# Row maxima of a head's two attention maps, by one instruction instead of two

## What was changed

For a differential head with a key width of at most 1024, the two `tensor_reduce` over the maps' scores become one over a three-dimensional view of the four banks, with two results per row. It waits for the second map's scores and raises `max_done` by two when it ends. For that, map 0 of a differential head always gets the first half of the banks and map 1 the second; other units take the half that the unit before them didn't. `region_free` waits for the last users of the halves that a unit needs. The wider heads (1040) and the selective heads keep their single maxima.

```diff
+        halves = []
+        for n, (kind, _, _, c) in enumerate(units):
+            halves.append(0 if kind == "diff" and c == 0 or wide(n) or not n else 1 - halves[-1])
+
         def region(n):
-            return 0 if wide(n) else (n % 2) * 1024
+            return halves[n] * 1024
+
+        def halves_of(n):
+            return {0, 1} if wide(n) else {halves[n]}
...
             def region_free(n):
-                consumed(n - 2)
-                if wide(n) or (n and wide(n - 1)):
-                    consumed(n - 1)
+                need, x = halves_of(n), n - 1
+                while need and x >= 0:
+                    if need & halves_of(x):
+                        consumed(x)
+                        need = need - halves_of(x)
+                    x -= 1
...
+            def maxima(m, hd):
+
+                both = head_units(m, hd)
+                k = k_no[both[0]]
+                dve.wait_ge(s_done, both[1] + 1)
+                if k >= NS:
+                    old = units[softmaxes[k - NS]]
+                    dve.wait_ge(o_read, out_no[(old[1], old[2])] + 1)
+                nc.vector.tensor_reduce(stat[:, k % NS:k % NS + 2, 1],
+                                        ps_s[:].rearrange("p (c w) -> p c w", c=2)[:, :, 0:width(m)],
+                                        AX.X, ALU.max, negate=True).then_inc(max_done, 2)
...
                 if i < len(steps):
                     m, hd = steps[i]
-                    for n in head_units(m, hd):
-                        maximum(n)
+                    if hd < 4 and width(m) <= 1024:
+                        maxima(m, hd)
+                    else:
+                        for n in head_units(m, hd):
+                            maximum(n)
```

## What the kernel has to compute

```python
s = jnp.einsum('bqhcd,bshcd->bhcqs', qc, kc2).astype(f32) * DC ** -0.5   # c: the two maps
p = jax.nn.softmax(jnp.where(mask, s, -jnp.inf), axis=-1)
a = p[:, :, 0] - lam * p[:, :, 1]
oc = jnp.einsum('bhqs,bshe->bqhe', a.astype(vc.dtype), vc)
```

## Where the time went without the edit

| | |
|---|---|
| time, median of 3 | 3836.71 us (3832.46 to 3844.99) |
| profiled execution, its own time | 3844.95 us |
| its span | 3843.3 us |
| mean granted clock of TensorE | 0.922 |
| busy share, PE / DVE / ACT / POOL | 88% / 50% / 30% / 25% |
| row maxima (L2625) | 108 instructions, from 2232.1 to 2874.0 us |
| DVE / ACT / PE busy from 2400 to 2500 us | 90.25 / 71.34 / 74.41 us |
| DVE / ACT / PE busy from 2500 to 2590 us | 83.23 / 62.34 / 63.85 us |

### Its profile

How to read it: one execution, slowest core, us unless ns; L and a number is a source line. 1 busy time by engine, 2 the same in 40 slices (tenths; PEclk the granted TensorE clock), 3 DMA queues, 4 the chain that set the end, 5 groups by cost and what they waited for, 6 DMA issues and landing times. The chain is left out here.

```text
span 3843.3 us, 51876 instructions
## 1 busy us (share of the span) xinstructions
PE 3380.1 (88%) x18171; PEld 2781.1 (72%) x18171; DVE 1919.4 (50%) x3309; ACT 1150.3 (30%) x2082; POOL 962.1 (25%) x922
## 2 busy tenths in 40 slices
PE   4988899977899999999799757774898899999998
PEld 2766676656799999888677523542467799999886
DVE  3255542224755555354445567998224755554353
ACT  3222222223411111243322245773354311111332
POOL 0000000002344444333111221121343344443342
PEclk7999999988999999999899766887899899999999
DMA  2110111104311111355211124463335311111454
GB/s 90 33 31 26 34 34 34 34 12 132 127 50 44 44 47 41 117 159 167 71 64 44 35 73 133 154 224 133 92 102 163 102 44 48 45 44 38 151 168 132
DMA packets 156853, 318.40 MB, mean 83 GB/s; under 512 B 24757, under 2 KB 77030, under 8 KB 156666
## 3 DMA queue, kind: packets, MB, share of 16 engines
q1 hardware_dynamic: 132218, 261.22, 21.7%
q0 software_dynamic: 16384, 44.06, 3.5%
q10 hardware_dynamic: 8064, 10.77, 0.9%
HBM read 287.49 MB, written 28.47 MB: 82 GB/s over the span
## 5 line engine op out<-in xcount | busy, mean ns | idle before, releaser
L226 PE MATMUL ps_up<-h,up_w 128*128 128x384 f32 (+1 forms) x6336 | 1043.7, 327 | 16.8 <-POOL up_w L1388 16.2
L226 PEld LDWEIGHTS ps_up<-h,up_w 128*128 128x128 f32 x6336 | 1040.5, 190 | 18.1 <-issue 17.9
L1386 POOL TENSOR_TENSOR up_w<-up_w,f_one 128x1024 fp32r<-128x1024 f32 x84 | 201.2, 2396 | 544.1 <-PE ps_up L226 529.9
L57 PE MATMUL d_psy<-d_w,d_l 128*128 128x512 f32 x780 | 304.0, 390 | 0.0
L59 PE MATMUL d_psy<-d_w,d_l 128*128 128x512 f32 x780 | 303.5, 389 | 0.0
L58 PE MATMUL d_psy<-d_w,d_l 128*128 128x512 f32 x780 | 303.5, 389 | 0.0
L846 PE MATMUL r_psp<-h_t,r_w 128*128 128x384 f32 (+1 forms) x768 | 256.3, 490 | 29.9 <-ACT r_q L1034 20.5
L850 PE MATMUL r_psp<-r_w,h_t 128*128 128x256 f32 (+1 forms) x1152 | 265.8, 384 | 0.0
L419 POOL CAST r_l<-mix_t 128x384 fp32r<-128x384 f32 (+1 forms) x24 | 13.9, 580 | 950.1 <-issue 898.0
L846 PEld LDWEIGHTS r_psp<-h_t,r_w 128*128 128x128 f32 x768 | 149.7, 200 | 121.7 <-ACT r_q L1034 22.4
L850 PEld LDWEIGHTS r_psp<-r_w,h_t 128*128 128x128 f32 (+1 forms) x1152 | 205.5, 183 | 36.9 <-issue 0.3
(11 more groups left out here) (461 smaller groups left out, 5686.6 us busy)
## 6 DMA issues: line engine op xcount, KB each, us to landing
up_w<-in_w_up SPq DMA_DIRECT2D x88, 512.0 KB, 3.5
down_stage<-in_w_down SPq DMA_DIRECT2D x68, 512.0 KB, 3.7
d_w<-in_w_down SPq DMA_DIRECT2D x64, 512.0 KB, 3.6
r_w<-in_w_rec SPq DMA_DIRECT2D x16, 1024.0 KB, 6.0
a_ring<-in_pool_ck POOLq DMA_DIRECT2D x64, 256.0 KB, 4.7
a_ring<-in_pool_ck SPq DMA_DIRECT2D x64, 256.0 KB, 4.5
a_ring<-in_pool_cv SPq DMA_DIRECT2D x64, 256.0 KB, 4.6
a_ring<-in_pool_cv POOLq DMA_DIRECT2D x64, 256.0 KB, 4.8
```

The lines of the kernel that those rows point to most:

```text
L57: pe.matmul(out, lhs[0], rhs[0], start=first, stop=False)
L226: mm = pe.matmul(out, w2[:, two, i // 2, k, :], h[i % 2][:, k], start=(n == 0), stop=(n == PARTS - 1))
L1386: nc.gpsimd.tensor_tensor(w2[:, two, 0], w_sb[:], one[:].unsqueeze(1).to_broadcast([P, KD, P]), ALU.mult).then_inc(high_done, 1)
```

## Forecast, written ahead of the run

VectorE was taken to set the pace, with ScalarE almost level. Later decisions cost 10.4 us, 8 after the discount, plus 1 through TensorE, less 2 saved: 7 us slower, 3844 us, range 3834 to 3853.

## Timing with the edit

The kernel needs nearly the same time, 0.29% more.

The changed kernel takes 3852.66 us (median of 15 runs, 3846.92 to 3859.05). Beside it the kernel before took 3842.97 us (median of 15, 3832.46 to 3848.63), so the three runs that the forecast started from lay low. The ratio is 1.0029 with a 95% interval of 1.0021 to 1.0037: slower by 9.7 us.

What follows compares the result with a forecast made beforehand.

Steps and rivals of the forecast that it cites:

- the discount for steps in which ScalarE starts late anyway: In about one step of four, a table load or sample exponential already delays ScalarE's exponentials: 10.4 us of loss becomes 8.
- Slower, through ScalarE's order: First exponential waits for both maps, 0.95 us later at width 896; decision 0.7 us later; net 7 us slower, 0.2%.
- The likeliest case: Whole kernel: a time within 0.3% of before, chance 0.70; slower by over 0.3% had 0.25, faster 0.05.
- The loss per width: Loss per head at widths 1024, 896, 768, 640, 512: 0.9, 0.7, 0.55, 0.35, 0.1 us; four heads each, 10.4 us.
- The steps of widths 128, 256 and 384 only save: At these narrow widths the merged maxima were to bring only the saving and no loss.
- The saving of 0.06 us a step: VectorE saves the fixed part of one instruction, 0.06 us in each of 32 steps, 2 us in all.
- 1 us more through TensorE's part scores: Where TensorE's part scores wait for the first exponential and VectorE then for the next scores: about 1 us added.
- The new halves ask for the same waits: The new halves of the banks add no waits, since a head waits for both halves anyway.

## Review

### Why the prediction missed the size of the loss, and where it was right

The main cause, shown: with one instruction for both maps, ScalarE's first exponential of a head starts only when both maxima are done, 0.94 us later at width 896. Everything behind it on ScalarE, its three counts for the bit search last, is late by the same, and VectorE waits for those counts before it can decide the bit: 14.8 us in all instead of 2.8. With that wait alone put into the old kernel, two single maxima and the old halves of the banks, the time rose by 13.9 us (ratio 1.0041) and the counts were waited for 15.0 us. The search stretch, from the first to the last of the 31 decisions, is 355.17 us in the old kernel and 362.78 in the changed one, 7.6 us more. With ScalarE's counts cut to 128 columns in both kernels it was only 0.9 us longer in the changed one.

The forecast of 3844 us lay 8.7 us under the measured 3852.66. Of these, 6.3 us are the starting time: the forecast stood on 3836.71 us, the median of three runs, where fifteen give 3842.97. The other 2.4 us are the loss itself, forecast as 7 us and measured as 9.7. The mechanism was right. The step of the sum that failed is the discount for steps in which ScalarE starts late anyway: it took 2.4 us off the loss, where 0.7 would have been right, as shown below. Some 2 us of the 9.7 lie outside the search stretch, by one profiled execution of each kernel, and their cause is open.

- **Slower, through ScalarE's order: right.** The forecast was 7 us slower, 0.2%; measured 9.7 us, 0.29% (0.21 to 0.37). From the starting time of fifteen runs the forecast shift would give 3850 us. The measured time lies at the upper edge of the stated range of 3834 to 3853. The likeliest case, a change within 0.3%, came out by the ratio, but its interval excludes no change at all: the chances spoke of a bound and not of whether a loss would be seen.
- **The loss per width: near for the waits.** The forecast was 0.9, 0.7, 0.55, 0.35 and 0.1 us in each of four heads at widths 1024, 896, 768, 640 and 512, 10.4 us in all. The rise of the decision's waits, by width and summed over four steps (128 and 256: seven steps):

| width | waits before, us | waits after, us | rise | forecast |
|---|---|---|---|---|
| 128 and 256 | 1.14 | 2.41 | 1.3 | 0 |
| 1024 | 1.33 | 5.29 | 4.0 | 3.6 |
| 896 | 0 | 3.63 | 3.6 | 2.8 |
| 768 | 0 | 2.35 | 2.4 | 2.2 |
| 640 | 0.28 | 1.06 | 0.8 | 1.4 |
| 512 | 0 | 0 | 0 | 0.4 |
| sum | 2.8 | 14.7 | 12.0 | 10.4 |

  At 640 and 512 the forecast left out a second reserve: in the old kernel ScalarE's first count had itself waited for VectorE, 0.25 to 0.42 us in the steps of width 512 and 0.17 in two of width 640, so a later exponential first used that up.

  A longer wait is not yet a longer step. From decision to decision the steps of widths 1024, 896 and 768 took 2.8, 4.5 and 2.6 us more than before, those of 640 and 512 took 0.4 and 0.3 us less. The five executions without the late exponential differ among themselves by 1.5 us at 1024 and 896, 0.03 at 768 and 2.3 at 640, so a single width is a rough figure, except 768.

- **"In about one step of four ScalarE starts its exponentials late anyway": the step that failed.** It took 2.4 us off, from 10.4 to 8. What it was worth is 0.7 us. One step of each width from 1024 to 512 has a table load ahead of the exponential, and there the decision's wait rose by 0.73, 0.89, 0.56, -0.04 and 0 us, 2.1 in all; the other fifteen steps rose by 8.6 us, 2.9 for one of each width. At 896, 768, 640 and 512 the load ends before the merged maxima do, so in the changed kernel it holds up nothing. Its timeline of ScalarE and VectorE in such a step:

```profile
2477.73 1.28 ACT L2337 ACT_TABLE_LOAD   x1
...
2478.07 2.03 DVE L2645 TENSOR_REDUCE a_stat<-a_pss 128x2 f32<-128x1792 f32 x1
...
2480.13 1.01 ACT L2337 ACTIVATE a_p<-a_pss,a_stat 128x896 f32<-128x896 f32 x1 [1.12 <-DVE a_stat L2645]
...
2486.43 0.17 DVE L2557 TENSOR_TENSOR a_cells<-a_count,a_enough 128x7 int32<-128x7 f32 x1 [0.89 <-ACT a_run L2412]
```

  The load is over at 2479.01, the exponential starts at 2480.13 and the decision waits 0.89 us, as in the steps without a load (0.98, 0.88 and 0.88). At 1024 a sample exponential did make the first exponential late in both kernels, but the decision already waited 1.33 us there before, so no reserve was left and the wait rose to 2.06.
- **"The steps of widths 128, 256 and 384 only save": wrong for 128 and 256 in the waits.** In five of their seven decisions VectorE had waited for ScalarE already before (0.15 to 0.37 us), and these waits rose by 1.3 us. Of that hardly anything reached the time: the stretch of these decisions took 73.2 us before and 73.4 after. It holds a wait of VectorE for TensorE of 24.0 us, which was 23.6 in the changed kernel.
- **The saving of 0.06 us a step: right.** A pair of maxima takes 2.36, 2.09 and 1.56 us at widths 1024, 896 and 640, the one instruction 2.29, 2.02 and 1.49, so 0.07 us less, some 2 us over 32 steps. The Trainium skill, page "Perfetto Trace Analysis", section "Optimizing Scalar/DVE Operations", gives about 125 ns of overhead for each VectorE instruction on PSUM; here merging gave about half of that.
- **1 us more through TensorE's part scores: not seen.** These scores did wait for the exponential, 20.5 us in all instead of 11.9, but VectorE waited 2.0 us less for TensorE than before. That is no gain of the change for sure: 1.4 of the 2.0 us lie in the heads of width 1040, whose maxima the change leaves alone, and in the old kernel with the late exponential alone the sum was 57.7 us against 57.9 before.
- **The new halves ask for the same waits: right as far as the traces show.** With them alone the search stretch was 355.09 and 354.92 us, and 355.17 and 356.10 in two executions of the old kernel; the times were 1.0014 (1.0001 to 1.0026) and 1.0004 (0.9991 to 1.0017) of it.

In the search stretch the forecast's terms were 8 us of later decisions, 1 us through TensorE and 2 us saved. Measured are 12.0, -2.0 and 1.8 us saved (26 of the 32 merged instructions lie in it), 8.2 us together, where the stretch grew by 7.6. So the forecast's 7 us come near these 7.6 by luck: the later decisions cost 4 us more than forecast, and TensorE 3 us less.

Of the 10.6 us between the two profiled spans, 7.6 lie in the search stretch. Another 0.85 us lie before the first maximum (2232.15 and 2233.00 us), where both kernels do the same. 2.2 us lie after the last decision: from there to the last maximum of the attention it is 272.88 us before and 275.10 after. That part was 272.7 to 272.9 us with the halves alone (twice) and in the second execution of the old kernel, and 278.1 with the wait alone and 278.1 with short counts in the changed kernel. But it was also 276.1 with short counts in the old kernel, which has no later exponential. So whether the change has a hand in it is open.

### What to carry to other kernels

Merging two instructions saves only the fixed part of one of them, here 0.07 us, but gives up the start of whatever could begin after the first: here nearly half of the pair's time, 0.5 us at width 512 to 1.1 at 1024. Before merging, follow the first result to its reader and look how much slack that engine has at the next point where the merging engine waits for it; 0.24 us was the whole slack here at width 896, though ScalarE was busy for only 30% of the span and 71% of this stage. The Trainium skill says the other half of this on its page "Perfetto Trace Analysis", section "Optimizing Scalar/DVE Operations": if Scalar or Vector aren't saturated but cause bubbles on other engines, breaking up instructions may let work be completed sooner. These runs agree in direction: two separate maxima let the exponential start sooner, and holding it back until the second cost 13.9 us. They go beyond that sentence, as VectorE was busy for 90% of this stage, and the wait that grew was its own.

### What the runs showed that I had not expected

Shortening ScalarE's counts from 1.15, 1.04 and 0.83 us to 0.40 us at most each brought the old kernel nothing (3843.6 against 3841.49 us), though VectorE's 2.8 us of waits for them were gone: its waits for TensorE's scores rose by 2.1 us.

TensorE's granted clock moves between its levels of 2.4 and 1.2 GHz in this stage. The same 16 matmuls of the sample values, at the first selective head, took 1.92 us in the kernel before, at a granted clock of 1.00; in the kernel after they took 3.59 us at 0.53. Timeline of TensorE and VectorE, kernel before:

```profile
2671.06 1.92 PE L2215 MATMUL a_pso<-a_ring,qi_t 128*32 128x512 f32 x16
...
2674.39 0.29 DVE L2625 TENSOR_REDUCE a_stat<-a_pss 128x1 f32<-128x128 f32 x1 [0.34 <-PE a_pss L2061]
```

and kernel after:

```profile
2679.59 3.59 PE L2225 MATMUL a_pso<-a_ring,qi_t 128*32 128x512 f32 x16
...
2684.59 0.29 DVE L2635 TENSOR_REDUCE a_stat<-a_pss 128x1 f32<-128x128 f32 x1 [2.01 <-PE a_pss L2071]
```

This place differs between the kernels, not only between executions. In all three kernels with the late exponential (the changed one, the wait alone, the changed one with short counts) the matmuls took 3.59, 3.14 and 3.22 us at a clock of 0.53 to 0.60, TensorE had stood idle for 1.27 to 1.53 us just before the transposes ahead of them, and the next maximum waited 1.9 to 2.0 us. In the five executions without it, two of them of the old kernel, they took 1.92 us at 1.00, the idle time was 0.72 to 0.89 us and the wait 0.34. Two heads later the difference between the old and the changed kernel is gone: the fourth selective maximum starts 78.5 us after the last decision before and 78.4 after, so this wait is not by itself the 2.2 us that the changed kernel loses behind that decision. What ties the later exponential to this clock was not tested.

Elsewhere executions of one program differ by as much. The four steps of width 640 took 41.80 us in one execution of the old kernel and 43.91 in another, 2 us, a quarter of the effect that was looked for here; only the stretch as a whole, with the waits named, told the kernels apart.
